# Sparse attention stage of a two-block transformer: half products between the steps of two batches, compression last

## The edit

Each product of a chunk can be issued in two halves, and a step S, T or PV of a batch stands between the halves. The scores of a batch are issued ahead of the transposes of the batch before. The order of chunks is new (ks, q0, q1, kw, vs, vw, q2, kc, q3, vc, then the four of the compression), and the lists of all engines follow it. VectorE raises a semaphore for each head's minimum instead of once for a batch, and ScalarE waits head by head. VectorE raises another for each half of the normalized probabilities. The compressed batches are two of eight heads, cA and cB, and come last; the compression is made late, keys and values apart. The compression's windows are copied straight from PSUM into place for the first 8 of 16 row pairs, and GpSimd copies the others from there. The first output product is split by token half. Buffers in SBUF are laid out in another order (the constants ahead of the weight slots).

```diff
-NSA_CHUNKS = ("kc", "vc", "ks", "q0", "kw", "vs", "q1", "vw", "q2", "ck0", "ck1", "cv0", "cv1", "q3")
+NSA_CHUNKS = ("ks", "q0", "q1", "kw", "vs", "vw", "q2", "kc", "q3", "vc", "ck0", "ck1", "cv0", "cv1")
...
-NSA_BATCHES = ("s0", "w0", "s1", "w1", "s2", "w2", "s3", "c0", "w3", "c1", "c2", "c3")
+NSA_BATCHES = ("s0", "s1", "w0", "w1", "s2", "w2", "s3", "w3", "cA", "cB")
...
+NSA_ROWS = ((0, 0), (0, 1), (0, 2), (0, 3), (1, 0), (1, 2), (1, 1), (1, 3))
+
+
+NSA_STEPS = (("S", "s0"), ("S", "s1"), ("T", "s0"), ("S", "w0"), ("T", "s1"), ("S", "w1"), ("T", "w0"), ("S", "s2"),
+             ("T", "w1"), ("S", "w2"), ("T", "s2"), ("S", "s3"), ("T", "w2"), ("S", "w3"), ("T", "s3"), ("turn", "k"),
+             ("w2", "k"), ("S", "cA"), ("T", "w3"), ("turn", "v"), ("S", "cB"), ("w2", "v"), ("T", "cA"), ("PV", "c0"),
+             ("PV", "c1"), ("T", "cB"))
...
-        def product_t(pe, c, g, ah, al, ready=None):
+        def product_t(pe, c, g, ah, al, ready=None, subs=(0, 1)):
 
             c, g = (c if isinstance(c, At) else At(c)), (g if isinstance(g, At) else At(g))
-            take(pe, c)
-            bank, s = claim(pe, g), c.mod(SLOTS)
-            for sub in range(2):
+            if 0 in subs:
+                take(pe, c)
+                claim(pe, g)
+            bank, s = acc[g.mod(2)], c.mod(SLOTS)
+            for sub in subs:
                 out = bank[:, sub * SEQ:(sub + 1) * SEQ]
                 for k in range(KT):
                     if ready and sub == 0:
@@ -382,19 +400,21 @@
                     mm(out, wh[:, s, cols], ah[:, k, :], start=(k == 0))
                     mm(out, wh[:, s, cols], al[:, k, :])
                     last = mm(out, wl[:, s, cols], ah[:, k, :], stop=(k == KT - 1))
-            last.then_inc(mm_done, 1)
-
-        def product_n(pe, c, g, ah, al, k0=0, nk=KT, total=KT, ready=None):
+            if 1 in subs:
+                last.then_inc(mm_done, 1)
...
+            def late_windows(i):
+
+                pool.wait_ge(gath, 2 * i + 1)
+                g.tensor_copy(rgh[:, i, 8:16, 0:HD], rgh[:, i, 0:8, 1:HD + 1].bitcast(F32)).then_inc(shifted, 1)
+                pool.wait_ge(gath, 2 * i + 2)
+                g.tensor_copy(rgl[:, i, 8:16, 0:HD], rgl[:, i, 0:8, 1:HD + 1].bitcast(F32)).then_inc(shifted, 1)
+
+            late_windows(0)
+            late_windows(1)
...
             def exps_of(b):
 
                 m = NSA_NTH[b]
-                act.wait_ge(n_max, m + 1)
                 if b[0] == "c":
-                    p = cp[:, int(b[1])].rearrange("p t h n -> p (t h) n")[:, :, 0:N_CMP]
+                    act.wait_ge(n_max, 8 * m + 8)
+                    p = cp[:, "AB".index(b[1])].rearrange("p t h n -> p (t h) n")[:, :, 0:N_CMP]
                     a.activation(p, p, ACT.Exp, scale=-1.0).then_inc(n_exp, 1)
                     return
-                s = ns[:, NSA_BIG.index(b) % 2]
-                for t in range(TT):
-                    for h in range(4):
-                        w = P * (t + 1)
-                        lo = h * P if t == 0 else 512 + h * SEQ
-                        ins = a.activation(s[:, lo:lo + w], s[:, lo:lo + w], ACT.Exp, scale=-1.0,
-                                           bias=negmax[:, m % 4, 4 * t + h:4 * t + h + 1],
-                                           accum_out=rowsum[:, m % 4, 4 * t + h:4 * t + h + 1])
+                s = ns[:, m % 2]
+                for n, (t, h) in enumerate(NSA_ROWS):
+                    act.wait_ge(n_max, 8 * m + n + 1)
+                    w = P * (t + 1)
+                    lo = h * P if t == 0 else 512 + h * SEQ
+                    ins = a.activation(s[:, lo:lo + w], s[:, lo:lo + w], ACT.Exp, scale=-1.0,
+                                       bias=negmax[:, m % 4, 4 * t + h:4 * t + h + 1],
+                                       accum_out=rowsum[:, m % 4, 4 * t + h:4 * t + h + 1])
                 ins.then_inc(n_exp, 1)
...
-            stage_hi(3, 4, 5, 6)
+            stage_hi(3, 4)
             q_take(0)
-            stage_hi(7)
+            stage_hi(5)
             act.wait_ge(ng_mm, 1)
             a.activation(gate_f[:].rearrange("p (t n) -> p t n", t=2),
                          aux[0:48, 4, 0:SEQ].rearrange("p (t n) -> p t n", t=2)[:, :, ::-1], ACT.Sigmoid).then_inc(ng_out, 1)
             exps_of("s0")
-            stage_hi(8, 9)
+            q_take(1)
+            stage_hi(6)
+            exps_of("s1")
             turned_out("s0")
+            stage_hi(7)
             exps_of("w0")
-            q_take(1)
-            stage_hi(10, 11)
+            stage_hi(8)
+            turned_out("s1")
+            stage_hi(9)
+            exps_of("w1")
+            q_take(2)
             turned_out("w0")
-            exps_of("s1")
+            stage_hi(10)
+            hold(0)
+            exps_of("s2")
+            turned_out("w1")
+            stage_hi(11)
+            hold(1)
+            exps_of("w2")
+            q_take(3)
+            turned_out("s2")
             stage_hi(12)
-            q_take(2)
-            hold(0)
-            turned_out("s1")
-            exps_of("w1")
-            stage_hi(13, 14)
-            turned_out("w1")
-            exps_of("s2")
+            exps_of("s3")
+            turned_out("w2")
+            stage_hi(13)
+            exps_of("w3")
+            stage_hi(14)
+            turned_out("s3")
+            hidden_k()
             stage_hi(15, 16)
-            hold(1)
-            turned_out("s2")
-            exps_of("w2")
-            hidden()
-            q_take(3)
-            turned_out("w2")
-            exps_of("s3")
-            exps_of("c0")
-            turned_out("s3")
-            exps_of("w3")
-            turned_out("c0")
-            exps_of("c1")
-            exps_of("c2")
+            exps_of("cA")
             turned_out("w3")
-            turned_out("c1")
+            hidden_v()
+            exps_of("cB")
+            turned_out("cA")
+            turned_out("cB")
             ys_hi_of(0)
-            exps_of("c3")
-            turned_out("c2")
             ys_hi_of(1)
-            turned_out("c3")
             ys_hi_of(2)
...
-            def t2_take(i):
+            def windows_take(i):
 
                 name = ("kc", "vc")[i]
                 g = NSA_GROUP[name]
                 dve.wait_ge(mm_done, NSA_CHUNK[name] + 1)
-                if i:
-                    dve.wait_ge(gath, 4 * i)
                 bank = acc[g % 2]
-                for half in range(2):
-                    for sh in range(2):
-                        ins = v.tensor_copy(
-                            t2[HD * sh:HD * sh + HD].rearrange("p (s h) n -> p s h n", h=2)[:, :, half, 0:SEQ - sh],
-                            bank[HD * half:HD * half + HD, :].rearrange("p (s n) -> p s n", s=2)[:, :, sh:SEQ])
+
+                def part(r, sh, half):
+                    return (r[HD * sh:HD * sh + HD, i, 0:8, 0:HD].rearrange("p j (s h n) -> p j s h n", s=2, h=2)[:, :, :, half, :],
+                            bank[HD * half:HD * half + HD, :].rearrange("p (s n j a) -> p a j s n", s=2, j=8, a=2)[:, sh])
+
+                for sh in range(2):
+                    for half in range(2):
+                        dst, src = part(rgh, sh, half)
+                        v.tensor_copy(dst, src)
+                v.tensor_copy(rgh[:, i, :, HD:HD + 2], pe_in[:, i]).then_inc(gath, 1)
+                dve.wait_ge(gath, 2 * i + 1)
+                for sh in range(2):
+                    for half in range(2):
+                        dst, src = part(rgl, sh, half)
+                        ins = v.tensor_tensor(dst, src, part(rgh, sh, half)[0].bitcast(F32), ALU.subtract)
                 ins.then_inc(acc_out[g % 2], 1)
-                nsa_out_of(dve, name)
-                src = t2[:].rearrange("p g (n r) -> p r g n", r=CMP_STRIDE)
-                for half in range(2):
-                    s_ap = src[:, 0:CMP_STRIDE:2, :, half:half + N_CMP]
-                    v.tensor_copy(rgh[:, i, 8 * half:8 * half + 8, 0:60].rearrange("p j (g n) -> p j g n", g=4), s_ap
-                                  ).then_inc(gath, 1)
-                v.tensor_copy(rgh[:, i, :, 60:62], pe_in[:, i]).then_inc(gath, 1)
-                dve.wait_ge(gath, 4 * i + 3)
-                for half in range(2):
-                    s_ap = src[:, 0:CMP_STRIDE:2, :, half:half + N_CMP]
-                    part = lambda r: r[:, i, 8 * half:8 * half + 8, 0:60].rearrange("p j (g n) -> p j g n", g=4)
-                    v.tensor_tensor(part(rgl), s_ap, part(rgh).bitcast(F32), ALU.subtract)
-                v.tensor_tensor(rgl[:, i, :, 60:62], pe_in[:, i], rgh[:, i, :, 60:62].bitcast(F32), ALU.subtract).then_inc(gath, 1)
+                v.tensor_tensor(rgl[:, i, :, HD:HD + 2], pe_in[:, i], rgh[:, i, :, HD:HD + 2].bitcast(F32), ALU.subtract
+                                ).then_inc(gath, 1)
...
-                for t in range(TT):
-                    for h in range(4):
-                        if t == 0:
```

(279 more changed lines are left out.)

263 lines of the change are left out of this document (137 added, 126 removed), and 3 rows, old and new, of the table NSA_STEPS.

## The computation

```python
k_c, v_c, k_s, v_s, k_w, v_w = split(rms_norm(x, kv_norm) @ kv_w, 6)      # 256 columns each
# compression: 15 windows of 32 tokens at stride 16, per group
kc = silu((windows(k_c) + pe_k) @ w1_k) @ w2_k                            # w1: 2048 x 256, w2: 256 x 64
vc = silu((windows(v_c) + pe_v) @ w1_v) @ w2_v
q, gate = split(rms_norm(x, g) @ w_in); gate = sigmoid(gate)              # three gates a head
o_c = softmax(q @ kc.T + bias, masked) @ vc
o_s = softmax(q @ k_s.T + bias, masked) @ v_s      # 256 tokens: all four selected blocks are within the top 16
o_w = softmax(q @ k_w.T + bias, masked) @ v_w      # the window of 512 holds the whole past
y = (gate_c * o_c + gate_s * o_s + gate_w * o_w) @ w_out
```

## Baseline

| | |
|---|---|
| median of 3 runs | 1325.32 us (1322.9 to 1330.29) |
| profiled execution | 1331.47 us, span 1329.5 us |
| granted TensorE clock, mean over the span | 0.959 |
| busy share of the span | PE 93%, PEld 82%, DVE 59%, ACT 45%, POOL 13% |
| chain that ended last | PE 80%, issue 6%, DVE 6%, ACT 5% |
| sparse attention stage, first product to output projection | 948 to 1101 us |

### Its profile

The page is one execution under the profiler, slowest core; times in us unless marked ns, Lnnn a source line. Parts: engine busy times, 40 slices in busy tenths (PEclk is TensorE's granted clock), DMA queues, the critical chain, the costliest instruction groups (busy, mean ns, idle before and its releaser), DMA issues.

```text
span 1329.5 us, 19058 instructions
## 1 busy us (share of the span) xinstructions
PE 1234.1 (93%) x7404; PEld 1087.9 (82%) x7404; DVE 780.6 (59%) x964; ACT 596.9 (45%) x827; POOL 170.9 (13%) x171
## 2 busy tenths in 40 slices
PE   6999999998899997999989799999888877999997
PEld 5899999997788886888868688887788756888876
DVE  5744664467788444555534677754775655777732
ACT  5634654343444333443433444443545744544430
POOL 1000000022232101211100122210101101122200
PEclk9989989998999998999989899999899989999999
DMA  8343334544355555345435355554343304355530
GB/s 337 116 162 127 124 147 147 174 174 159 138 190 184 211 189 197 132 153 191 158 127 190 142 182 180 182 195 177 134 160 136 149 1 156 133 186 189 190 127 32
DMA packets 32002, 212.00 MB, mean 159 GB/s; under 512 B 4197, under 2 KB 4861, under 8 KB 7624
## 3 DMA queue, kind: packets, MB, share of 16 engines
q1 hardware_dynamic: 28936, 201.68, 42.1%
q0 software_dynamic: 2720, 9.26, 2.0%
q10 hardware_dynamic: 288, 0.23, 0.1%
HBM read 210.08 MB, written 1.07 MB: 159 GB/s over the span
## 4 chain that ended last, share of the span: by engine, by line
PE 80%; issue 6%; DVE 6%; ACT 5%; DMA 1%; POOL 1%; SPq 0%; DVEq 0%; POOLq 0%; ACTq 0%
PE acc L369 42%; PE acc L448 17%; PE acc L450 9%; PE aux L369 6%; ACT ns L993 2%; ACT wh L342 1%; PE acc L405 1%; PE acc L409 1%; PE acc L407 1%; DVE ns L1529 1%; DMA raw<-in_stream 1%; PE aux L502 1%; PE aux L1930 1%; DVE wl L350 1%; DVE x L1419 1%
## 5 line engine op out<-in xcount | busy, mean ns | idle before, releaser
L342 ACT ACTIVATE wh<-raw 128x2048 fp32r<-128x2048 f32 x190 | 364.1, 1917 | 331.8 <-PE acc L369 203.9
L350 DVE TENSOR_TENSOR wl<-raw,wh 128x2048 fp32r<-128x2048 f32 x130 | 297.9, 2294 | 280.2 <-ACT wh L342 280.1
L448 PE MATMUL acc<-hx,wh 128*128 128x512 f32 x960 | 341.0, 401 | 1.1 <-DVE hx L1330 1.1
L450 PE MATMUL acc<-hx,wl 128*128 128x256 f32 x960 | 270.5, 282 | 0.0
L369 PE MATMUL acc<-hx,wh 128*128 128x256 f32 x1280 | 241.7, 292 | 4.6 <-issue 2.2
L448 PEld LDWEIGHTS acc<-hx,wh 128*128 128x128 f32 x960 | 181.2, 189 | 47.3 <-issue 2.0
L369 PEld LDWEIGHTS acc<-hx,wh 128*128 128x128 f32 x1280 | 207.1, 199 | 8.5 <-issue 5.6
L369 PE MATMUL acc<-hx,wl 128*128 128x256 f32 x640 | 185.2, 289 | 0.0
L450 PEld LDWEIGHTS acc<-hx,wl 128*128 128x128 f32 x960 | 182.6, 190 | 0.0
L357 DVE TENSOR_TENSOR wl<-raw,wh 128x1024 fp32r<-128x1024 f32 x120 | 154.0, 1283 | 35.4 <-ACT wh L342 35.4
L369 PEld LDWEIGHTS acc<-hx,wl 128*128 128x128 f32 x640 | 127.1, 199 | 0.0
(11 more groups left out here) (303 smaller groups left out, 1786.4 us busy)
## 6 DMA issues: line engine op xcount, KB each, us to landing
raw<-in_stream SPq DMA_DIRECT2D x190, 1024.0 KB, 4.8
bias_b<-in_bias POOLq DMA_DIRECT2D x7, 512.0 KB, 3.8
grow<-in_grows POOLq DMA_DIRECT2D x4, 512.0 KB, 4.7
nbias<-strip POOLq DMA_DIRECT2D x4, 512.0 KB, 4.9
x<-in_x SPq DMA_DIRECT2D x2, 512.0 KB, 4.2
y<-x SPq DMA_DIRECT2D x1, 1024.0 KB, 3.9
decay<-in_decay POOLq DMA_DIRECT2D x1, 512.0 KB, 3.8
growb<-in_grows POOLq DMA_DIRECT2D x1, 512.0 KB, 3.9
```

The costliest lines, as they stand in the source:

```text
L342: nc.scalar.activation(wh[:, s, :], raw[:, s, :], ACT.Copy).then_inc(hi_ready, 1)
L350: nc.vector.tensor_tensor(wl[:, s, :], raw[:, s, :], wh[:, s, :].bitcast(F32), ALU.subtract).then_inc(lo_ready, 1)
L448: nc.tensor.matmul(out[:, :], wh[:, s, cols], hx[:, k].rearrange("p a n -> p (a n)"), start=(k == 0), stop=False, skip_group_check=True)
L450: last = nc.tensor.matmul(out[:, 0:SEQ], wl[:, s, cols], hh[:, k, :], start=False, stop=(k == KT - 1), skip_group_check=True)
```

## Expected

The prediction took TensorE as the limit of the sparse attention stage, idle 23.6 us. With 13 us left idle, 11 us gained plus 2 us from the clock made 13 us, to 1312 us, range 1302 to 1321 us.

## Timing with the edit

Change in run time: -1.6%.

The changed kernel takes 1306.97 us (median of 4 runs, 1305.2 to 1308.02) against 1327.55 us for the kernel before (4 runs): a ratio of 0.9838, 95% interval 0.9806 to 0.9870, or about 20.6 us less. The profiled executions span 1303.1 and 1329.5 us.

What follows compares the result with a forecast made beforehand.

Steps and rivals of the forecast that it cites:

- TensorE idles in the stage and the change takes the waits of the middle away: Sparse attention stage: TensorE idle 23.6 of 153.0 us; nearly all waits of the middle expected to go.
- They go because a transpose stands two or more half products behind its scores: Middle of the stage: half products and another batch's scores between scores and transposes remove waits of 9.0 and 6.2 us.
- 4 to 5 us of waiting stay behind w3: Behind w3, TensorE waits some 4 to 5 us for VectorE's copy of the compressed keys, behind exponentials, rounding and split.
- 13 us of idle time left, of them 2 at the start and 6 at the end: TensorE in the stage: 13 of 23.6 us idle stay, including 2 for the second normalized input and about 6 at cA-to-output chain.
- 2 us from the clock: Last 21 us of the stage, granted clock 0.81 against 0.93: products there may give back 2 us.
- the slower end: Eight transposes of s and w batches each wait 4.4 us: 35 against 23.6 us, time 1337 us; slower given 0.07.

## Afterwards

### Why the time fell, and what the prediction missed

**The main cause is two things of about equal size.** The first is the signal per head. The signal is the semaphore that VectorE raises for each head's minimum, so that ScalarE need not wait for all eight. Without it, VectorE waits for all of a batch's exponentials and ScalarE for all of its minima, and in the new order the loop through the two lists took about 12 us a batch, more than TensorE's 10.2 us of work. With the signal the exponentials run beside the minima. Taking only the signal out of the changed kernel put it at 0.9931 (0.9905 to 0.9957) of the kernel before instead of 0.9838 (0.9806 to 0.9870), 9 us back by the medians and 12 by the ratios; putting only the signal into the kernel before gave 0.9932 (0.9905 to 0.9959), 9 us as well. The second is the rest of the change, which without the signal is the same 0.9931. The two ratios multiplied are 0.9863, within the interval of what was measured for the whole change. In the traces the rest alone shortened the stage from 174.67 to 164.43 us. Which part of the rest carries this is not settled. The layout alone measured 0.9987 (0.9957 to 1.0016). Products whole instead of halved left the time at 0.9839 (0.9802 to 0.9877), and scores no longer ahead of the transposes at 0.9855 (0.9799 to 0.9911), both with the signal in place; they were not left out together, so each may stand in for the other. The order of the chunks, the late compression in two batches, the shorter copy of its windows and the semaphore for each half of the probabilities were not tried alone.

**TensorE idles in the stage and the change takes the waits of the middle away: right.** The waits of the transposes for probabilities (9.0 us) and of the scores for copies (6.2 us) are gone; from the stage's first product on, TensorE works 92.33 of 92.34 us.

**They go because a transpose stands two or more half products behind its scores, and with them nearly all waits of the middle: the first half held, the second failed.** With only the signal per head taken out of the changed kernel, the transposes waited for nothing and the scores 0.3 us for copies, so the new order does take these two waits away. But the middle did not come free: the values waited 5.7 us for ScalarE's copies of the transposes, the wait for the compressed keys grew from 4.4 to 8.1 us, and the stage took 164.4 us, 10.8 us more than with the signal. The prediction looked at the delay of one batch and found room. It did not add up what VectorE's list holds from one batch to the next, and it gave the signal per head no price at all. With the signal gone but VectorE's idle time filled by splits and copies that stood behind it, the values' wait fell to 1.4 us and the stage from 164.4 to 158.5 us, and VectorE now waited for TensorE's scores, 2.08 to 3.46 us at three batches in a row, where it had waited 0.96 us at the first of them and not at the others. That shows the loop at work. The PSUM page of the Trainium skill ("PSUM — Partial Sum Buffer", section "Engine vs sequencer instructions") calls the queues of ScalarE, VectorE and GpSimd strict FIFO (first in, first out); the traces agree: with the signal gone, VectorE stood idle for 3.69 us at the head of a normalization and did nothing that stood behind it.

**4 to 5 us of waiting stay behind w3, the last of the eight selected and window batches, for the copy of the compressed keys: right**, 4.4 us, and by the chain that was named. The chain of waits of the changed kernel there (start, length, what):

```profile
1037.04 2.04 ACT ns L1025 x9
1039.10 0.82 ACT ns L1025 x3
1039.99 0.68 ACT ns L1025 x3
1040.67 1.81 ACT wh L358
1042.50 2.29 DVE wl L366
1044.79 0.34 DVE cmp_s L1536
1045.18 0.48 PE aux L1946 x2
1045.66 5.12 PE acc L385 x24
...
1052.63 2.98 PE acc L385 x24
```

Exponentials, rounding, split and copy follow one another, as forecast, and then TensorE's transposes. This wait also hides others: with the products whole, five new waits came to 4.3 us, but the wait for the keys fell to 1.6 us and TensorE was busy for 1.9 us less, so the stage took 153.84 us against 153.65.

**13 us of idle time left, of them 2 at the start and 6 at the end: too much.** 8.2 us were left, none at the start and 3.6 in the four waits of the end (2.0, 0.7, 0.5 and 0.4 us). The 2 us at the start were put down to the second normalized input. In the trace before, that input was written by 953.74 us; the idle 2.23 us there ended at 967.90 us, just behind VectorE's copy of the second compression product (vc) out of the accumulator that the next product takes:

```profile
965.01 2.79 DVE L1465 COPY t<-acc 64x512 f32<-64x512 f32 x4
...
967.90 0.48 PE L369 MATMUL acc<-hx,wh 128*128 128x256 f32 x2 [2.23 <-issue]
```

In the new order vc comes late, and the wait is gone. **2 us from the clock: too little.** The 1102 matmuls were busy for 145.5 us instead of 151.0, at a granted clock of 0.97 instead of 0.94. The last 21 us ahead of the unbroken output products (1056 to 1077 us after) did rise, from 0.81 to 0.92, but so did the stretch ahead, which the prediction left out: from 0.95 in the first 107 us before to 1.00 in the first 92 us after. The sum was a gain of 13 us; the stage gave 21.0 us, 15.5 of idle time and 5.5 of busy time. The time, 1306.97 us, lay inside the range of 1302 to 1321 us, and the slower end, with a wait at each transpose, did not come. The 1316.07 us without the signal lie inside the range as well, so the time alone does not speak for the mechanism.

### What to carry to other kernels

When two engines hand a batch back and forth, add up each engine's list from one batch to the next, its idle waits included: if that exceeds the period of the engine that should be the limit, that engine waits somewhere, however the steps are spread: here at the values instead of at the transposes. Signal pieces as they are ready, so that producer and consumer overlap, or put independent work into the producer's wait; here one semaphore raised per head instead of per batch was worth about 9 us of 1320. Before paying for a finer order on the busiest engine, look for the wait that ends last in the stage: small waits ahead of it can come out of it, as those of the whole products did.

### What the runs showed of the hardware

A wait of TensorE cost more than its length. Behind the 4.4 us wait of the changed kernel, 24 matmuls took 5.12 us, where the next 24 of the same product took 2.98. The window over them, and the one behind it:

```profile
1045.66:1050.78 5.12, 5.12 (x26) 4.79 (x27) 2.73 (x4) 2.31 (x3) 0.00 (x0) 0.50 0.61 205
1050.78:1056.00 5.22, 5.22 (x50) 4.68 (x50) 4.48 (x5) 3.19 (x2) 0.00 (x0) 0.98 0.47 163
```

The granted clock was 0.50 there, 1.2 of 2.4 GHz, with TensorE busy throughout, and 0.98 in the next 5.2 us. With the products whole, the wait at this place was 1.6 us, and in the 5.3 us behind it the clock stayed at 1.00. In the other runs of the new order this wait was 5.5, 7.3 and 8.1 us, and the first matmuls behind it took 0.41 us each, as in the changed kernel, and not 0.28 as with the products whole. So one wait of 4.4 us cost some 2.1 us more, and five of 0.9 us or less left the mean clock of their stage at 0.99. The Trainium skill's page "TensorE: Matmul & The Clock Gate" (section "What's actually happening") says that the throttled clock is the default and that activity releases it; the two windows agree, with 0.50 right behind the wait and 0.98 behind the products that followed it.
